# Differential attention: the two maps are summed and transposed in one accumulation on TensorE

**Trace summary.** One profiled execution on the slowest core, in us unless ns is written; L12 is line 12 of the kernel. 1 busy time (PEld: TensorE's weight loads), 2 busy tenths in 40 slices (PEclk: granted clock), 3 DMA queues, 4 the chain that ended last, 5 costly groups with the idle time before them and its releaser, 6 DMA issues.

```text
span 2348.6 us, 26820 instructions; the slowest of 8 cores (2331.2 to 2348.6 us)
## 1 busy us (share of the span) xinstructions
PE 1572.9 (67%) x8264; PEld 796.1 (34%) x8264; DVE 1272.1 (54%) x2446; ACT 816.1 (35%) x1596; POOL 84.0 (4%) x126
## 2 busy tenths in 40 slices
PE   1127787859506500756666676659479999999976
PEld 0023443324204200423344343334134444444433
DVE  0266547558777876367767767757721110111158
ACT  1252322233107100547666666652243332111111
POOL 0000000003000000100000000000000000000000
PEclk9659888879758855875555555569789999999988
DMA  8901323449303100653112222112610000122253
GB/s 145 215 1 49 91 60 93 126 128 182 104 0 92 47 0 4 151 112 79 30 29 46 47 42 48 30 50 97 148 47 19 19 19 18 30 44 45 45 134 135
DMA packets 81019, 164.36 MB, mean 70 GB/s; under 512 B 37296, under 2 KB 43056, under 8 KB 74224
## 3 DMA queue, kind: packets, MB, share of 16 engines
q0 software_dynamic: 23568, 61.95, 16.4%
q1 hardware_dynamic: 57312, 100.71, 13.5%
HBM read 169.63 MB, written 51.79 MB: 94 GB/s over the span
## 4 chain that ended last, share of the span: by engine, by line
PE 40%; DVE 35%; issue 11%; DMA 6%; ACT 5%; SPq 2%; DVEq 1%; POOL 0%; ACTq 0%; POOLq 0%
PE m_ps L679 7%; DVE m_q L1314 4%; DVE m_zz L1312 4%; DVE m_X L1316 4%; DVE m_X L1376 4%; PE m_ps L606 4%; PE m_ps L672 4%; PE m_ps L526 3%; DVE m_X L1113 3%; PE m_ps L510 3%; DMA m_X<-xin 3%; DVE m_nmx L1362 2%; PE m_ps L638 2%; PE m_ps L639 2%; DVE m_stats L1071 2%
## 5 line engine op out<-in xcount | busy, mean ns | idle before, releaser
L725 ACT ACTIVATE m_Y<-m_ps 128x640 bf16<-128x640 bf16 (+4 forms) x304 | 190.0, 654 | 382.2 <-PE m_ps L526 139.7
L1362 DVE TENSOR_REDUCE m_nmx<-m_ps 128x1 f32<-128x1280 f32 (+1 forms) x192 | 216.4, 1132 | 94.3 <-PE m_ps L510 57.5
L919 ACT ACTIVATE m_X<-m_ps,m_nmx 128x1280 bf16<-128x1280 f32 (+1 forms) x192 | 199.7, 1040 | 17.0 <-DVE m_nmx L1362 16.2
L725 ACT ACTIVATE m_X<-m_ps 128x128 f32<-128x128 f32 (+4 forms) x264 | 115.1, 462 | 219.0 <-PE m_ps L639 93.1
L510 PE MATMUL m_ps<-m_X 68*128 68x512 bf16 (+1 forms) x384 | 155.1, 539 | 41.3 <-ACT m_X L919 38.5
L526 PE MATMUL m_ps<-m_identb,m_X 128*128 128x128 bf16 x704 | 86.8, 297 | 130.8 <-DVE m_X L1376 116.0
L679 PE MATMUL m_ps<-m_X,m_wr 128*128 128x512 bf16 x768 | 173.6, 379 | 0.0
L1476 DVE SCALAR_TENSOR_TENSOR m_Y<-m_ps,m_bfno,m_X 128x512 bf16<-128x512 f32 x48 | 36.0, 751 | 245.9 <-PE m_ps L679 245.9
L476 PE MATMUL m_ps<-m_identf,m_X 128*96 128x128 f32 x8 | 2.8, 428 | 230.1 <-DVE m_X L1316 229.5
L1468 DVE CAST m_U<-m_ps 128x512 bf16<-128x512 f32 x48 | 33.1, 692 | 192.9 <-PE m_ps L617 192.9
L526 PEld LDWEIGHTS m_ps<-m_identb,m_X 128*128 128x128 bf16 x704 | 65.5, 133 | 176.1 <-issue 175.9
(11 more groups left out here) (184 smaller groups left out, 2731.4 us busy)
## 6 DMA issues: line engine op xcount, KB each, us to landing
m_X<-xin SPq DMA_DIRECT2D x24, 512.0 KB, 8.3
m_wr<-wmod POOLq DMA_DIRECT2D x12, 1024.0 KB, 22.2
m_wr<-win_e POOLq DMA_DIRECT2D x12, 1024.0 KB, 12.3
m_wr<-win_o POOLq DMA_DIRECT2D x8, 1024.0 KB, 17.0
m_wr<-wfno POOLq DMA_DIRECT2D x8, 1024.0 KB, 9.9
nk<-m_X SPq DMA_DIRECT2D x24, 256.0 KB, 2.1
nv<-m_Y SPq DMA_DIRECT2D x24, 256.0 KB, 2.9
zs<-m_Y SPq DMA_DIRECT2D x16, 384.0 KB, 2.5
```

The source lines that it names most:

```text
L725: e.activation(out=out, in_=in_, func=AF.Copy, scale=scale).then_inc(*q.up(*label))
L919: e.activation(out=K.Pm[i % 2][m][:, 0:n], in_=K.bank(3 * m, 3)[:, 0:n], func=AF.Exp, bias=K.nmx[:, c:c + 1], scale=1.0, accum_out=K.Z[:, ...
L1362: e.reduce_max(out=K.nmx[:, c:c + 1], in_=K.bank(3 * m, 3)[:, 0:256 if kind else 1280], axis=AX.X, negate=True).then_inc(*q.up("nm", i, m))
```

**Starting point.**

- median of 3 runs: 2399.51 us (2352.75 to 2414.37)
- the profiled execution: 2350.14 us, span 2348.6 us
- busy over the whole span: PE 1572.9, DVE 1272.1, ACT 816.1 us
- busy from 1100 to 1500 us, which lies inside attention: PE 271.6, DVE 288.8, ACT 260.2 us
- ACT, exponential of 128 x 256, and reading a row sum: 470 ns, 203 ns
- ACT, output of a unit: copy, square, reading the sum: 274, 277, 194 ns

**Computes.**

```python
def _diff_attn(q, k, v, lam):            # per head: two maps m = 0, 1 of width DH = 64
    def block(qi):
        s = jnp.einsum('bqhmd,bkhmd->bhmqk', qi, kf) * (DH ** -0.5)
        p = jax.nn.softmax(s, axis=-1)
        a = p[:, :, 0] - lam * p[:, :, 1]
        return jnp.einsum('bhqk,bkhe->bqhe', a, vf)      # e runs over 2 * DH = 128
...
o = _diff_attn(q_r, k_all, v_all, lam)
o = o * lax.rsqrt(jnp.mean(jnp.square(o), axis=-1, keepdims=True) + LN_EPS)
```

**Change tried.** VectorE no longer adds the two maps. It writes a 128 x 128 matrix dg with cmb on its diagonal (the identity times cmb, row by row). TensorE makes each block of 128 keys with two matmuls that accumulate in fp32: map 0 as weights against the identity, then map 1 as weights against dg. That is the transpose of map 0 + cmb times map 1. The blocks are now fp32, four to a bank, so a long unit takes three rounds (4, 4 and 2 blocks in banks 6, 7 and 6) where it took two of 5 blocks. ScalarE copies three pieces, and the product with V waits for a piece at every fourth block. The two dg matrices take the room of a constant that moves into a larger buffer; that part of the diff, at the start of the program, is left out below.

```diff
--- before.py
+++ after.py
@@ -104,7 +104,7 @@
         self.nmr2 = sb("nmr2", [128, 3], F32)
         self.identf = sb("identf", [128, 128], F32)
         self.identb = sb("identb", [128, 128], BF16)
-        self.pswf = sb("pswf", [128, 128], F32)
+        self.pswf = self.Y[:, 27648:27904].bitcast(F32)
         self.pswb = sb("pswb", [128, 128], BF16)
         self.A8 = sb("A8", [128, 2, 64], F32)
         self.h0 = sb("h0", [128, 2, 64], F32)
@@ -124,6 +124,7 @@
         self.Z = sb("Z", [128, 2, 2, 12], F32)
         self.rz1 = sb("rz1", [128, 2], F32)
         self.cmb = sb("cmb", [128, 2], F32)
+        self.dg = [sb(f"dg{i}", [128, 128], BF16) for i in range(2)]
         self.ssq = sb("ssq", [128, 2, 12], F32)
         self.w2 = sb("w2", [128, 12], F32)
         self.var = sb("var", [128, 12], F32)
@@ -232,6 +233,11 @@
     return 16 * "qk".index(kind) + 2 * h + tb
 
 
+def rounds(kind):
+
+    return [(0, 6, 0, 2)] if kind else [(0, 6, 0, 4), (1, 7, 4, 4), (2, 6, 8, 2)]
+
+
 def unit(i):
 
     h, t = divmod(i, 12)
@@ -517,13 +523,14 @@
 
         def a_t(i):
             h, t, kind = unit(i)
-            q.wait_ge("A", i)
-            for r in range(1 if kind else 2):
-                b = 6 + r
+            q.wait_ge("dg", i)
+            for r, b, k0, n in rounds(kind):
                 take(b)
-                for k in range(2 if kind else 5):
-                    kb = 5 * r + k
-                    mm = e.transpose(K.bankb(b)[:, k * 128:(k + 1) * 128], K.Pm[i % 2][0][:, kb * 128:(kb + 1) * 128], K.identb[:])
+                for k in range(n):
+                    ks = slice((k0 + k) * 128, (k0 + k + 1) * 128)
+                    po = K.bank(b)[:, k * 128:(k + 1) * 128]
+                    e.matmul(po, lhsT=K.Pm[i % 2][0][:, ks], rhs=K.identb[:], start=True, stop=False)
+                    mm = e.matmul(po, lhsT=K.Pm[i % 2][1][:, ks], rhs=K.dg[i % 2][:], start=False, stop=True)
                 mm.then_inc(*q.up("AT", i, r))
                 frees[b] = [("ATv", i, r)]
 
@@ -533,12 +540,11 @@
                 q.wait_ge("V", h)
                 q.wait_ge("Vc", h)
             take(6)
-            q.wait_ge("ATv", i, 0)
             po = K.bank(6)[:, 384:512]
             tiles = [10 + 2 * ((t - 8) // 2), 11 + 2 * ((t - 8) // 2)] if kind else range(10)
             for k, vt in enumerate(tiles):
-                if k == 5:
-                    q.wait_ge("ATv", i, 1)
+                if k % 4 == 0:
+                    q.wait_ge("ATv", i, k // 4)
                 mm = e.matmul(po, lhsT=K.AT[i % 2][:, k, :], rhs=K.V[h % 2][:, vt, :], start=(k == 0), stop=(k == len(tiles) - 1))
             mm.then_inc(*q.up("pv", i))
             frees[6] = [("O", i)]
@@ -911,7 +917,7 @@
             h, t, kind = unit(i)
             n = 256 if kind else 1280
             if i >= 2:
-                q.wait_ge("AT", i - 2, 0 if unit(i - 2)[2] else 1)
+                q.wait_ge("AT", i - 2, 0 if unit(i - 2)[2] else 2)
             if t == 0 and m == 0 and h >= 2:
                 q.wait_ge("ob", h - 2)
             q.wait_ge("nm", i, m)
@@ -923,10 +929,9 @@
             kind = unit(i)[2]
             if i >= 2:
                 q.wait_ge("pv", i - 2)
-            for r in range(1 if kind else 2):
-                n = 2 if kind else 5
+            for r, b, k0, n in rounds(kind):
                 q.wait_ge("AT", i, r)
-                copy(K.AT[i % 2][:, 5 * r:5 * r + n, :].rearrange("q t n -> q (t n)"), K.bankb(6 + r)[:, 0:128 * n], "ATv", i, r)
+                copy(K.AT[i % 2][:, k0:k0 + n, :].rearrange("q t n -> q (t n)"), K.bank(b)[:, 0:128 * n], "ATv", i, r)
 
         def o_ev(i):
             h, t, kind = unit(i)
@@ -1363,7 +1368,6 @@
 
         def comb(i):
             h, t, kind = unit(i)
-            n = 256 if kind else 1280
             q.wait_ge("ex", i, 0)
             q.wait_ge("ex", i, 1)
             c = i % 2
@@ -1372,8 +1376,9 @@
             e.scalar_tensor_tensor(out=K.cmb[:, c:c + 1], in0=K.Z[:, h % 2, 0, t:t + 1], scalar=K.nlam[:, 0:1], in1=K.rz1[:, c:c + 1],
                                    op0=ALU.mult, op1=ALU.mult).then_inc(*q.up())
             q.wait_own()
-            P0, P1 = K.Pm[i % 2][0][:, 0:n], K.Pm[i % 2][1][:, 0:n]
-            e.scalar_tensor_tensor(out=P0, in0=P1, scalar=K.cmb[:, c:c + 1], in1=P0, op0=ALU.mult, op1=ALU.add).then_inc(*q.up("A", i))
+            if i >= 2:
+                q.wait_ge("AT", i - 2, 0 if unit(i - 2)[2] else 2)
+            e.tensor_scalar_mul(out=K.dg[c][:], in0=K.identb[:], scalar1=K.cmb[:, c:c + 1]).then_inc(*q.up("dg", i))
 
         def var(h):
             q.wait_ge("O", 12 * h + 11)
```

More of the change, by code:

```diff
@@ L1481, in dve_program @@
     q.wait_ge("psw")
-    e.tensor_copy(out=K.pswb[:], in_=K.pswf[:]).then_inc(*q.up("pswb"))
+    e.tensor_copy(out=K.pswb[:], in_=K.pswf).then_inc(*q.up("pswb"))
     q.wait_ge("subg")
@@ L1744, in sp_program @@
         src = dr[{"psw": "pswap", "Dcol": "ssm_d"}.get(nm, nm)]
-        e.dma_start(out=t[:], in_=src).then_inc(*dma.up(nm, nm))
+        e.dma_start(out=t if nm == "psw" else t[:], in_=src).then_inc(*dma.up(nm, nm))
     for n in range(6):
```

**Outcome.** The kernel now needs 0.73% less time.

The changed kernel takes 2334.61 us in the median of its 7 runs. Its time is 0.9927 times that of the kernel before, with a 95% interval of 0.9907 to 0.9947: 17 us less, where about 50 had been forecast.

A forecast was written before the change was run, and what follows sets the result against it. A ring of waits bounds attention; at full clock ScalarE binds, saving 77 us in long units and some 15 elsewhere. At a mean clock near 0.8 about 55 us goes, from about 2350 to 2300 us, range 2250 to 2365.

The forecast's parts named there:

- a ring of waits: Attention: every engine idles in a ring of about 6.2 us a plain long unit; the change takes the 1.55 us combine off.
- The terms given for a turn: Plain long unit, us: factor 0.6, combine 1.55, to TensorE 0.25, transposes 1.03, scores 1.37, maximum 1.49; about 6.2.
- The doubled transposes: TensorE in a long unit: transposes grow from 1.03 to about 2.06 us at the present pace.
- the term of the third round: Long unit's transposes: the third round, which needs bank 6 back, adds perhaps 0.1 us to the turn.
- The other terms: Long unit: a 128-column multiply on VectorE, 0.2 us by estimate; the turn at clock 0.59 about 6.0 us.
- The strongest rival: Long units: clock stays low, third round waits for ScalarE, turn grows 0.3 to 6.5 us; about 2370 us, no own chance.
- a mean near 0.8: TensorE in attention: busier, it is granted more clock, not full throughout; a mean near 0.8 saves about 55 us.
- Full clock makes a turn about 5.2 us: Long units at full clock: ring under 5 us, ScalarE binds with two exponentials, output and three copies, about 5.2 us.
- The saving against 6.5 us: Long units at full clock: 1.2 us saved in each of 64, against a mean turn of 6.5 us.
- Some 15 us in the short ones and the modulation rows.: Short units and modulation rows: some 15 us saved at full clock, besides the long units' 77 us.
- its 55 us: Whole kernel: the saving expected with a mean clock near 0.8, about 55 us.
- its 77 and 15 at full clock: Savings at full clock: 77 us over 64 long units, some 15 us in short units and modulation rows.

**Why the prediction was right in its direction and wrong in its size.**

The prediction said 2300 us from about 2350, some 50 us less. Measured were 17 us less (ratio 0.9927, interval 0.9907 to 0.9947), and 2334.61 us.

**The main cause** of the small gain is the third round of transposes. Blocks of 128 keys in fp32 fit four to a bank, so the ten blocks of a long unit (a tile of 128 queries that sees 1280 keys) no longer fit in the two free banks. The last two have to wait until ScalarE has copied the first four out of bank 6. Taking the third round away, with every matmul and every copy kept, made the kernel 48 us faster (0.9721 of the time before; 33 to 64 us by the ends of the two intervals). That is 65 us less than before the change, more than the forecast. With TensorE's clock held up by filler matmuls (extra matmuls whose result nobody reads, put where it waits anyway) the round still cost 21 us (0.9750 to 0.9660; 5 to 36 us).

Point by point. A turn is the time from one unit's combine factor to the next one's:

- *Attention is a ring of waits (combine on VectorE, transposes, scores and maximum of map 1, next combine), and the combine is the part of it that goes.* Right. The terms given for a turn add up to 6.3 us, and 6.2 was measured. With the combine cut to a tenth of its columns on the old kernel, and nothing else changed, the kernel took 0.9666 of the time before, 78 us less. The steps from there to the changed kernel are: to 0.9721 for the second matmul, dg (the 128 x 128 matrix with the factors on its diagonal) and the fp32 copies, 13 us, which is within the noise of the two runs; and 48 us for the third round. This leaves 17.
- *The doubled transposes take 1.03 us more at the low clock, and the third round, which needs bank 6 back, "perhaps 0.1".* This is the step that failed: the term of the third round was mis-sized. No measured number stood behind the 0.1. When the second round ends, ScalarE is inside an exponential of 1.32 us, and the copy that empties bank 6 stands behind it. The third round began 0.36 us late on average: 0.58 us at full clock and 0.20 us at the low one. That is 23 us over the 64 long units of a core, and the round's whole cost was 48 us. The other terms held: dg took 0.25 us where 0.2 was estimated, and a plain turn at the low clock 6.1 us where 6.0 was summed.
- *The strongest rival: a low clock together with a third round that waits for ScalarE, about 2370 us.* It named this wait, but priced it at 0.3 us and tied it to a low clock. It is longest at the full one, where the first two rounds are over soonest.
- *TensorE, busier than before, would be granted more clock, "a mean near 0.8".* The direction was right, the size was not: 0.56 rose to 0.68. TensorE alternates between its two levels, 1.2 and 2.4 GHz. Without the third round the clock was 0.77, and with two filler matmuls of 512 columns in each long unit of the changed kernel it was 0.85 and the kernel 42 us faster. The Trainium skill, page "TensorE: Matmul & The Clock Gate", section "What's actually happening", puts it that the throttled state is the default and activity releases it; the filler runs agree, as added work alone raised the clock.
- *Full clock makes a turn about 5.2 us, with ScalarE binding.* The number was close and the reason wrong, which is luck. Turns of the changed kernel at full clock took 5.3 us on average, but what held them was the wait for the third round. ScalarE's own work was bared only when that round was gone and the clock held: 4.4 to 4.7 us for a plain turn, of which ScalarE was busy for 4.3. The forecast added up durations that overlap: an exponential of 1.32 us and the reading of its row sum, 0.20 us, take 1.30 us together before the next instruction starts (1255.39 to 1256.69 in the timeline of the changed kernel). So a ScalarE sum that was too long stood in for a wait that was missing. (The saving against 6.5 us is also 1.3 us and not 1.2.)
- *"Some 15 us in the short ones and the modulation rows."* Wrong in sign, and no measured number stood behind it. The turn from the last long unit to the first short one (256 keys), in which a row of the next layer's modulation is made as well, grew from 7.48 to 8.90 us, 11 us over 8 heads. VectorE is idle there (2.99 us ahead of one maximum), so its saving is worth nothing, while the doubled transposes and the last copy ahead of the product with V lie bare, and the modulation matmuls met the low clock more often (3.13 us on average, 2.48 before). Without the third round this turn was 6.50 us, so 19 of the 48 us lie there. With the clock held up by filler it was 6.61 us with the third round kept, and 6.66 in the old kernel: at an equal clock this loss is gone.

Added up in the forecast's own terms, the miss stands in two places. Of its 55 us some 46 were for long units and 9 for the rest, if they are shared out as its 77 and 15 at full clock. The long units gained 30 us, at a clock of 0.68 in place of 0.8, and the turn to the short units lost 11. Both go back to the third round, since without it the clock was 0.77 and that turn shorter than before the change.

Was the gain just clock? No. The old and the changed kernel, both with filler and at a mean clock of 0.84 and 0.85 in attention, took 0.9876 and 0.9750 of the time before. The change is worth 23 to 30 us there, no less than the 17 us without filler.

What stays open: how the 48 us split between the wait itself and the clock that its gaps cost. 21 us remain with the clock held, close to the 23 us by which the third rounds begin late, but the filler also moves the other waits. A layout in which the last two blocks take the free half of a score bank was not tried. The Trainium skill, page "PSUM — Partial Sum Buffer", section "PSUM bank collisions raise a hardware error", says to guard by semaphore each bank and quadrant (by bank is the simple version), not each address; ScalarE's copy out of that half would then have to end before the next scores, which is again on the ring. No run here shows it.

**What to carry to other kernels.**

When work moves to TensorE and its output grows from bf16 to fp32, count the PSUM banks before the matmuls: a round more that reuses a bank waits for the engine that empties it, and that engine's list says when. Here that round cost 48 us, 21 with the clock held up, while leaving out half of the transposing matmuls gave back only about 20. Where a ring of waits leaves TensorE idle and at the low clock, a few matmuls in a stretch where it waits anyway are a cheap probe, and here gave 1.2% on the old kernel and 1.8% on the changed one. Price a saving in each kind of unit: where its engine is idle already, only the costs of the change remain. And when an engine's need is summed from durations, check in a timeline whether they overlap.

**What the runs showed of the hardware.**

- More work made TensorE's part faster. With two 512-column matmuls added in each long unit, the mean clock in attention went from 0.68 to 0.85 and its mean scores matmul of 512 columns from 521 ns to 458 ns (1100 to 1400 us in both).
- With half of the transposing matmuls left out the clock was 0.52 where it had been 0.68, so that TensorE's busy time from 1100 to 1400 us was 229.5 us, against 224.9 us with all of them. The saving of work was paid back in pace.
- The back-to-back spacing of the 128-column matmuls with their own weights was 0.055 us at full clock and 0.106 us at half, in the timelines of the changed kernel.
- ScalarE starts an instruction before the one ahead of it has ended: the exponential of 1280 columns from 1255.39 to 1256.71, the reading of its row sum from 1256.60, the next copy at 1256.69, in the timeline of the changed kernel.
